# Eight-core attention and gated ConvFFN layer: last down chunks in three column parts, halo value products in pairs, turns placed among the gates

### Which function is being tuned?

```python
# one post-norm layer, x is (1, 512, 1024) float32
def trunk(x):                                  # DEPTH = 1, so layer 0 only, whose mixer is the attention
    x = layer_norm(ALPHA * x + dilated_attention(x, w_in, w_out), g[0], b[0])
    return layer_norm(ALPHA * x + conv_ffn(x, w_up, conv_w, conv_b, w_down), g[1], b[1])

def dilated_attention(h, w_in, w_out):         # 3 groups of 8 heads of 128: (window, dilation) =
    qkv = h @ w_in                             #   (128, 1), (512, 4), (2048, 16)
    q, k, v = rotary(qkv.q) * 128 ** -0.5, rotary(qkv.k), qkv.v
    o[g], lse[g] = softmax over the dilated causal window of group g, times v
    return sum_g(softmax_over_groups(lse)[g] * o[g]) @ w_out

def conv_ffn(h, w_up, conv_w, conv_b, w_down): # D_FF = 2816
    gate, val = split(h @ w_up, 2)
    conv = conv_b + sum_t(conv_w[t] * gate shifted by 2 - t tokens)   # causal, width 3
    return (silu(conv) * val) @ w_down
```

### What does the change do?

- `halo_values` runs after every second chunk, for two chunks together, and the halo's last pair after the first turn of `orow`. A third buffer `y_third` holds the inputs meanwhile (`vloc_rows` now shares its place with that buffer). In `weigh_local` both own products come ahead of both halo products.
- The last head of `halo_projection` comes ahead of the turn of `x1`, and `met_rows` of the halo in the middle of `value_up(0)`; `value_up(1)` and `value_up(2)` are no longer cut in two.
- In the feed-forward stage each `turn_up` stands behind the next chunk's `gate_up` instead of two of them behind the downs. ScalarE's and VectorE's orders follow.
- The last two down chunks go together into three other banks, in parts of 256, 128 and 128 columns; the row statistics are taken in four blocks of 128 columns.
- The second half of the first strided keys is rotated ahead of the queries.

```diff
-            vloc_rows = at("vloc_rows", [P, D])
-            y = (y_even, y_odd)
+            with ExitStack() as raw:
+                vloc_rows = sb("vloc_rows", [P, D], F32, raw)
+            y_third = at("y_third", [P, 2, H, J, RES])
+            y = (y_even, y_odd, y_third)
...
-        LAST_BANK = 2
+        LAST_BANKS, LAST_PARTS = (2, 3, 0), (slice(0, CW), slice(CW, CW + P), slice(CW + P, 2 * CW))
...
-                for v, pt in ((vloc_back[:, :], pt_back), (vloc_rows[0:ROWS, :], pt_rows)):
+                by_window = ((vloc_back[:, :], pt_back), (vloc_rows[0:ROWS, :], pt_rows))
+                for v, pt in by_window:
...
+                for v, pt in by_window:
+                    begins = pt is pt_back
...
-                halo_values(k)
+                if k % 2 == 1:
+                    halo_values(k - 1)
+                    halo_values(k)
...
+            halo_values(KT - 2)
...
-            halo_projection(range(3, H - 1))
+            halo_projection(range(3, H)).then_inc(att_ready, 1)
...
-            halo_projection([H - 1]).then_inc(att_ready, 1)
...
-            def value_up(c, halves=range(2)):
+            def value_up(c):
...
-                if halves[0] == 0:
-                    arrived(n)
-                    if c >= 2:
-                        pe.wait_ge(value_stored, c - 1)
+                arrived(n)
+                if c >= 2:
+                    pe.wait_ge(value_stored, c - 1)
...
-                for k in (k for half in halves for k in ((0, 1, 4, 5), (2, 3, 6, 7))[half]):
+                for k in (0, 1, 4, 5, 2, 3, 6, 7):
...
+                    if c == 0 and k == 2:
...
+                        met_rows(MET_HALO_BANK, square(N_MEAN4), small[:, 22:24], lnh_stats).then_inc(met_halo, 1)
...
-                if halves[-1] == 1:
-                    last.then_inc(value_ready, 1)
+                last.then_inc(value_ready, 1)
...
-                                  start=c == 0 and f == 0, stop=c == UPS - 2 and f == 1)
+                                  start=c == 0 and f == 0, stop=c == UPS - 3 and f == 1)
...
-            def down_last():
...
-                c, n = UPS - 1, AT["down", UPS - 1]
-                pe.wait_ge(hidden_ready, c + 1)
-                pe.wait_ge(last_half_in, 16)
-                arrived(n)
-                w = rows(slot(n))
-                for part in range(2):
+            def down_last(part):
...
+                cs = LAST_PARTS[part]
+                for c in (UPS - 2, UPS - 1):
+                    n = AT["down", c]
+                    pe.wait_ge(hidden_ready, c + 1)
+                    if c == UPS - 1:
+                        pe.wait_ge(last_half_in, 16)
+                    arrived(n)
+                    w = rows(slot(n))
...
-                            at_ = half * S + part * CW
-                            last = mm(bank[half * OWN:(half + 1) * OWN, LAST_BANK + part, 0:CW], hid[:, c % HIDS, f, :],
-                                      w[:, f, at_:at_ + CW], start=f == 0, stop=f == 1)
-                    last.then_inc(f_ready, 1)
+                            last = mm(bank[half * OWN:(half + 1) * OWN, LAST_BANKS[part], 0:cs.stop - cs.start], hid[:, c % HIDS, f, :],
+                                      w[:, f, half * S + cs.start:half * S + cs.stop], start=c == UPS - 2 and f == 0,
+                                      stop=c == UPS - 1 and f == 1)
+                last.then_inc(f_ready, 1)
...
             value_up(0)
-            met_rows(MET_HALO_BANK, square(N_MEAN4), small[:, 22:24], lnh_stats).then_inc(met_halo, 1)
-            value_up(1, [0])
             pe.wait_ge(varh_ready, 1)
             mm(bank[:, MET_HALO_BANK, 3:4], square(N_MEAN4), small[:, 24:25], start=True, stop=True).then_inc(met_halo, 1)
-            value_up(1, [1])
-            value_up(2, [0])
+            value_up(1)
             pe.wait_ge(lnh_done, 1)
             for j in range(2):
                 last = nc.tensor.transpose(bank[:, XT_HALO_BANK, j * P:(j + 1) * P], x1_halo[:, j * P:(j + 1) * P], ident[:, :])
             last.then_inc(x1_halo_turned, 1)
-            value_up(2, [1])
+            value_up(2)
             gate_up(0)
             gate_up(1)
             turn_up(0)
             gate_up(2)
+            turn_up(1)
             value_up(3)
             down(0)
-            turn_up(1)
-            turn_up(2)
             for a in range(3, UPS, 2):
                 if a > 3:
                     value_up(a)
                 value_up(a + 1)
                 gate_up(a)
+                turn_up(a - 1)
                 gate_up(a + 1)
+                turn_up(a)
+                down(a - LAG)
                 if a + 1 < UPS - 1:
-                    down(a - LAG)
                     down(a + 1 - LAG)
-                    turn_up(a)
-                    turn_up(a + 1)
-            turn_up(UPS - 2)
-            down(UPS - 4)
             turn_up(UPS - 1)
             down(UPS - 3)
-            down(UPS - 2)
-            down_last()
+            for part in range(len(LAST_PARTS)):
+                down_last(part)
...
             for k in range(KT):
...
-                if k >= 2:
-                    sc.wait_ge(v_done, k - 1)
+                if k >= 3:
+                    sc.wait_ge(v_done, k - 2)
...
-                    last = act_(y[k % 2][:, :, :, :, r], src, ACT.Copy)
+                    last = act_(y[k % 3][:, :, :, :, r], src, ACT.Copy)
...
+            gate(1)
             for a in range(3, UPS, 2):
-                gate(a - 2)
...
+                store_gate(a)
...
+                if a + SPLITS < UPS:
+                    high(gate0 + a + SPLITS)
...
-                for c in (a, a + 1):
-                    store_gate(c)
-                    if c + SPLITS < UPS:
-                        high(gate0 + c + SPLITS)
-            gate(UPS - 2)
+                store_gate(a + 1)
+                if a + 1 + SPLITS < UPS:
+                    high(gate0 + a + 1 + SPLITS)
+                gate(a)
...
+            rope_k(LOCALS, 1)
...
             for i in range(LOCALS + 1, STEPS):
-                rope_k(i - 1, 1)
+                if i > LOCALS + 1:
+                    rope_k(i - 1, 1)
...
             for k in range(KT):
...
-                if k >= 2:
-                    dv.wait_ge(v_done, k - 1)
+                if k >= 3:
+                    dv.wait_ge(v_done, k - 2)
...
-                    last = nc.vector.tensor_copy(y[k % 2][:, :, :, :, r], src)
+                    last = nc.vector.tensor_copy(y[k % 3][:, :, :, :, r], src)
...
-            for c in range(UPS):
-                if c >= 1:
-                    taps(c - 1)
-                if c + SPLITS < UPS:
-                    low_half(gate0 + c + SPLITS, 0)
-                if c == UPS - 1:
-                    taps(c, [0])
-                if c >= 1:
-                    hidden(c - 1)
-                if c + SPLITS < UPS:
-                    low_half(gate0 + c + SPLITS, 1)
-            taps(UPS - 1, [1, 2])
+            low(gate0 + SPLITS)
+            for c in range(2):
+                taps(c)
+                low_half(gate0 + c + 1 + SPLITS, 0)
+                hidden(c)
+                low_half(gate0 + c + 1 + SPLITS, 1)
+            for a in range(3, UPS, 2):
+                taps(a - 1)
+                if a + SPLITS < UPS:
+                    low_half(gate0 + a + SPLITS, 0)
+                hidden(a - 1)
+                taps(a)
+                if a + SPLITS < UPS:
+                    low_half(gate0 + a + SPLITS, 1)
+                hidden(a)
+                if a + 1 + SPLITS < UPS:
+                    low(gate0 + a + 1 + SPLITS)
+            taps(UPS - 1)
...
-            dv.wait_ge(down_done, UPS - 1)
+            dv.wait_ge(down_done, UPS - 2)
...
-            for part, cs in enumerate(parts):
+            for part, cs in enumerate(LAST_PARTS):
...
-                tt(z[:, cs], z[:, cs], bank[:, LAST_BANK + part, 0:CW], ALU.add).then_inc(z2_ready, 1)
+                tt(z[:, cs], z[:, cs], bank[:, LAST_BANKS[part], 0:cs.stop - cs.start], ALU.add).then_inc(z2_ready, 1)
...
-                last = nc.vector.bn_stats(small[:, 6 * part:6 * part + 6], z[:, cs])
+                for block_ in range(cs.start // P, cs.stop // P):
+                    last = nc.vector.bn_stats(small[:, 6 * block_:6 * block_ + 6], z[:, block_ * P:(block_ + 1) * P])
...
-            nc.vector.bn_aggr(small[:, 38:40], small[:, 0:12]).then_inc(ln2_stats, 1)
+            nc.vector.bn_aggr(small[:, 38:40], small[:, 0:24]).then_inc(ln2_stats, 1)
...
```

More of the change, by code:

```diff
@@ L742, in own_values @@
                     for h in hs:
-                        last = mm(own_out(h), own_rows(y[k % 2][:, g, h, :, :]), w[:, g, h * E:(h + 1) * E], start=False,
+                        last = mm(own_out(h), own_rows(y[k % 3][:, g, h, :, :]), w[:, g, h * E:(h + 1) * E], start=False,
                                   stop=k == KT - 1 and g == 1, skip_group_check=True)
@@ L750, in halo_values @@
                     for h in range(H):
```

(2 more changed lines are left out.)

### Where does the old version spend its time?

The page is one execution under the profiler, slowest core; times in us unless marked ns, Lnnn a source line. Parts: engine busy times, 40 slices in busy tenths (PEclk is TensorE's granted clock), DMA queues, the critical chain, the costliest instruction groups (busy, mean ns, idle before and its releaser), DMA issues.

```text
span 330.1 us, 6484 instructions; the slowest of 8 cores (327.8 to 330.1 us)
## 1 busy us (share of the span) xinstructions
PE 317.0 (96%) x2733; PEld 264.2 (80%) x2733; DVE 200.7 (61%) x356; ACT 117.6 (36%) x226; POOL 89.8 (27%) x55
## 2 busy tenths in 40 slices
PE   3999999999999999999999999999999999999991
PEld 3989977887888878887889988888658986876940
DVE  0234638699795997699679752222446866663344
ACT  1103436551516331561235542222710835333110
POOL 0011352949826385629364000000010000000001
PEclk9999999999999999999999999999999999999998
DMA  7999999999956153343615999999999999999001
GB/s 169 313 331 336 343 324 355 334 321 342 341 196 248 38 216 125 131 138 119 196 61 183 339 321 341 338 342 343 336 350 294 329 339 325 338 343 339 7 2 32
DMA packets 13292, 84.32 MB, mean 255 GB/s; under 512 B 1616, under 2 KB 2384, under 8 KB 4048
## 3 DMA queue, kind: packets, MB, share of 16 engines
q1 hardware_dynamic: 13184, 83.78, 75.5%
q10 hardware_dynamic: 80, 0.13, 0.1%
HBM read 83.64 MB, written 0.26 MB: 254 GB/s over the span
## 4 chain that ended last, share of the span: by engine, by line
PE 72%; issue 23%; DMA 2%; DVE 1%; POOL 0%; SPq 0%; POOLq 0%; DVEq 0%
PE bank L587 9%; PE bank L588 9%; PE bank L589 9%; PE bank L743 5%; PE bank L569 3%; PE bank L604 3%; PE bank L613 3%; PE bank L614 3%; PE bank L615 2%; PE bank L751 2%; PE bank L684 2%; PE bank L685 2%; PE bank L686 2%; PE bank L827 2%; PE bank L541 2%
## 5 line engine op out<-in xcount | busy, mean ns | idle before, releaser
L1196 DVE TENSOR_TENSOR ring_low<-ring,wh 128x1024 fp32r<-128x1024 f32 x36 | 59.9, 1692 | 18.3 <-ACT wh L1007 18.2
L1007 ACT ACTIVATE wh<-ring 128x1024 fp32r<-128x1024 f32 x54 | 54.0, 1048 | 11.7 <-DMA ring<-in_w 9.9
L1498 POOL TENSOR_TENSOR ring_low<-ring,wh 128x1024 fp32r<-128x1024 f32 x18 | 50.4, 2820 | 8.7 <-ACT wh L1007 8.7
L587 PE MATMUL bank<-inputs,wh 128*128 128x512 f32 x128 | 51.6, 403 | 0.1
L588 PE MATMUL bank<-inputs,wh 128*128 128x512 f32 x128 | 50.6, 396 | 0.0
L589 PE MATMUL bank<-inputs,ring_low 128*128 128x512 f32 x128 | 50.5, 395 | 0.0
L1512 POOL TENSOR_TENSOR krot<-krot 128x512 f32<-128x512 f32 x16 | 25.8, 1613 | 39.7 <-DVE krot L1226 39.7
L1030 ACT ACTIVATE p<-p,stats 128x128 f32<-128x128 f32 (+1 forms) x24 | 9.9, 414 | 58.3 <-DVE stats L1259 58.3
L587 PEld LDWEIGHTS bank<-inputs,wh 128*128 128x128 f32 x128 | 24.0, 188 | 6.1 <-issue 1.0
L589 PEld LDWEIGHTS bank<-inputs,ring_low 128*128 128x128 f32 x128 | 24.1, 188 | 5.9
L588 PEld LDWEIGHTS bank<-inputs,wh 128*128 128x128 f32 x128 | 24.1, 188 | 5.1
(11 more groups left out here) (185 smaller groups left out, 632.9 us busy)
## 6 DMA issues: line engine op xcount, KB each, us to landing
ring<-in_w SPq DMA_DIRECT2D x53, 1024.0 KB, 16.7
later<-in_w SPq DMA_DIRECT2D x17, 1024.0 KB, 16.5
xnat<-in_xnat SPq DMA_DIRECT2D x1, 2048.0 KB, 29.2
norms<-in_norms SPq DMA_DIRECT2D x1, 1793.0 KB, 10.9
xrest<-in_xt SPq DMA_DIRECT2D x2, 632.0 KB, 24.1
ring<-in_first SPq DMA_DIRECT2D x4, 256.0 KB, 6.1
ring<-in_w SPq DMA_DIRECT2D x2, 512.0 KB, 9.5
later<-in_w SPq DMA_DIRECT2D x2, 512.0 KB, 26.0
```

The costliest lines, as they stand in the source:

```text
L587: mm(o, high[:, k, cs], inputs[:, :, 0, k, :], start=k == 0, stop=False)
L1007: act_(wh[m % SPLITS][:, hs], slot(n)[:, hs], ACT.Copy).then_inc(high_ready, 1)
L1196: tt(slot_low(n)[:, hs], slot(n)[:, hs], wh[m % SPLITS][:, hs].bitcast(F32), ALU.subtract).then_inc(low_dve, 1)
L1498: add(slot_low(n)[:, hs], slot(n)[:, hs], wh[m % SPLITS][:, hs].bitcast(F32), ALU.subtract).then_inc(low_pool, 1)
```

### How long did it take before?

| | value |
|---|---|
| time of the profiled execution | 332.25 us |
| span of its slowest core (all: 327.8 to 330.1) | 330.1 us |
| TensorE matmul (PE) | 317.0 us busy, 96% |
| VectorE (DVE) | 200.7 us, 61% |
| ScalarE (ACT) | 117.6 us, 36% |
| GpSimd (POOL) | 89.8 us, 27% |
| granted TensorE clock of the cores | 0.992 to 0.997 of full |
| TensorE waiting for another engine or a DMA | 5.1 us for the first weights, 1.2 us for `small`, 0.4 us for `x1`, 0.3 us unexplained |

### What was expected?

The prediction took TensorE, 96% busy, to bound the kernel wherever the change acts. Its terms summed to 2.45 us saved, with small extra gains and new waits possible, giving 329.5 us, range 328.6 to 330.9.

### What happened to the run time?

Change in run time: -0.85%.

The changed kernel takes 329.18 us (median of four runs, 328.49 to 329.73) against 332.02 us for the kernel before: ratio 0.9915, 95% interval 0.9894 to 0.9936. In a second comparison, on another occasion, it was 330.26 against 332.43 us, ratio 0.9932, interval 0.9912 to 0.9952. It is faster by 2.2 to 2.8 us. All times here are medians of fast runs, without the executions of about 350 us and more in which the cores of a die had a lower granted clock; a ratio need not be the quotient of the two medians beside it.

The account below looks back on a forecast made before the run.

Parts of the forecast that it names:

- A change of tile shape: TensorE, value stage: a visit costs 0.14 us on top of 0.055 per own-value matmul; a halo visit costs 0.11 us.
- Feed-forward stage: Turns moved from between downs and values: four full-width visits and re-entries to the values vanish, about 0.28 us each, 1.1 us.
- Value stage: Halo visits drop from eight to four, saving 0.4 us; grouped local products save one own and one halo visit, 0.25 us.
- The third buffer: Value stage, buffer for weighted inputs: together with uncut values it may give a few tenths of a us more.
- the uncut value products: Value products no longer cut in two: together with the third buffer they may give a few tenths of a us more.
- First layer norm: The halo head fills TensorE's 0.37 us of idle time before x1's turn, worth about 0.35 us.
- Tail: Behind the last product: last add and statistics cover 128 columns instead of 256, nearly halving each, 0.35 us saved.
- Early key rotation: First strided keys rotated earlier: frees nothing, as TensorE does not wait there.
- The feared other side: Turns among gates tie TensorE to VectorE and ScalarE: 0.9 us wait in each of four rounds, about 333.2 us; slower: 0.06.

### Why was the prediction right, and where it was not?

The kernel got faster by 2.84 us, and the main cause is that TensorE changes less often between products in tiles of different shape. Grouping the narrow halo products of the value stage by two chunks, and putting the transposes of the feed-forward stage next to the full-width gate products, removes changes of shape and no arithmetic. With the transposes put back behind the downs, that stage grew from 62.52 to 63.66 us; with the halo products put back after every chunk, the value stage grew from 39.86 to 40.72 us. Together these are 2.0 of the 2.9 us that the trace accounts for.

**A change of tile shape costs 0.11 to 0.16 us, whatever the work in the visit.** The prediction took 0.14 us for a visit to the tiles of 64 output rows and 0.11 us for those of 32 from two group sizes of the same product. Measured: dealing the same value products out in 18 more visits cost 2.38 us, 0.13 us each, where 2.25 us was expected; the feed-forward stage, with 10 changes of shape instead of 18 up to its last turn, was 1.17 us shorter, 0.15 us for each that went; and two own products that became neighbours were 0.16 us shorter together. Placing both transposes side by side ahead of the gates, with as many changes of shape as in the changed kernel, gave 62.49 us against its 62.52, so it is the number of changes and not the neighbour of a single transpose that counts. The Trainium skill, "TensorEngine Tiling (Array Packing)", Key Properties, says that a change of tiling mode, and not of the tile alone, drains TensorE. The trace agrees: where the value products were dealt out in more visits, no wait stands between the pieces, and the first product behind each change starts 0.20 us after the last one ahead of it, against 0.055 us on average from one own product to the next.

**Feed-forward stage, predicted 1.1 us, measured 1.17.** The step, that four visits to full-width tiles and four re-entries to the values go by moving the transposes, held.

**Value stage, predicted 0.65 us, measured 0.87.** The step, fewer visits to the narrow tiles at 0.11 us each, had the price right and the count too low. Halo visits were counted, but with the halo of chunk 6 moved behind the first transpose, the own products of chunks 6 and 7 became neighbours too: 3.64 us instead of 2 x 1.90. The third buffer, of which the prediction hoped for a few tenths, gave nothing: with it kept and the halo products after every chunk, the stage took 40.72 us, as before. Nor did the uncut value products: the stretch that holds them takes 6.84 us in both kernels, as they are interrupted three times in either order.

**First layer norm, predicted 0.35 us, measured 0.33.** The number is right, the working behind it only in part. The prediction let the last halo head fill the 0.37 us for which TensorE had waited for `x1`, and counted nothing else. The head took 0.57 us behind the turn, its visit to the narrow tiles included, and all of that went, as the time from the halo products to the turn stayed at 2.30 us. In return 0.24 us came back ahead of the value products, which now follow the transposes at once and wait for ScalarE's copy. That the further 0.20 us of the head and the 0.24 us that came back nearly cancel is luck.

**Tail, predicted 0.35 us, measured 0.21, less 0.03 for the products in parts.** This term, for statistics and adds of 128 columns instead of 256, was mis-sized. The prediction halved the times with the columns, but a statistics instruction of 128 columns takes 0.29 us against 0.43 for 256, and an add 0.29 against 0.41: 0.14 and 0.12 us saved, not 0.21 each. The merge of four blocks instead of two took 0.26 us instead of 0.21.

**Early key rotation, predicted nothing, measured 0.37 us.** This step was wrong. It held that TensorE does not wait there, though the list of waits before the change had 0.3 us ahead of the first strided scores, marked "issue", a wait for which the profile shows no releaser. The timeline shows one: GpSimd's addition to the rotated keys ended at 75.78 us and the scores began at 75.88, 0.1 us later. With the rotation early the addition ended over 2 us ahead of them; put back, with nothing else altered, the stretch took 140.38 us again, against 140.02.

**The feared other side came, in part.** The prediction named transposes that tie TensorE to the other engines, 0.9 us in each of four rounds. In the first profile there was no such wait. In a repeat of the changed kernel one core of eight waited 1.05 us for a hidden part, and with the rotation put back one waited 1.2 us. Each time ScalarE had waited long, 8.6 and 8.8 us, for one gate chunk to land. The new order of the engines is not shown to be the cause: with the old order on all engines a core that waited 7.2 us for that chunk lost 0.3 us at the same place. How much of the difference between 2.84 and 2.17 us in the two comparisons is due to such waits, and how much to the scatter at the start, stays open.

The sum of the terms was 2.45 us and the time 329.5 us; the trace gives 2.92 us and the measured time is 329.18. The missed 0.37 us of the rotation and the 0.22 us too little in the value stage outweigh the 0.17 us too much in the tail. That the time came out within 0.3 us of the forecast is luck in part, as these errors have opposite signs and the start of the kernel alone scatters by over 2 us from core to core.

### What carries over to other kernels?

Where TensorE is busy all the time and its products come in tiles of several shapes, count the changes of shape: take the price from two group sizes of one product in the trace (here 0.055 us per product and 0.14 us per visit), and order independent work so that equal shapes are neighbours. A wait marked "issue" is not free time; look in the timeline for what ended just before it on another engine. Where one engine both splits incoming weights and computes what TensorE needs soon, look at several profiles for a chunk that lands late: here it delayed TensorE on some cores in some executions only.

### What did the hardware show that was not expected?

The start decides most of the scatter. From their first product to the first strided one the cores of the changed kernel's two profiles took 45.3 to 48.6 us; in the stretches behind that they agree within 0.2 us up to the feed-forward stage. Two cores of one execution, core 3 and then core 6, show two causes, a wait and a clock. First the timeline of TensorE:

```profile
8.33 6.93 PE L543 MATMUL bank<-xw,ring 128*128 128x196 f32 x24 [1.00 <-DMA ring<-in_first]
...
4.05 8.22 PE L543 MATMUL bank<-xw,ring 128*128 128x196 f32 x32 [4.05 <-DMA ring<-in_first]
```

Then two windows of core 3 and one of core 6 (window; length; busy time and instructions of PE, PEld, DVE, ACT, POOL; granted clock; DMA share; GB/s):

```profile
9.00:13.00 4.00, 4.00 (x14) 4.00 (x13) 1.67 (x2) 1.02 (x2) 0.00 (x0) 1.00 1.03 333
14.00:18.00 4.00, 4.00 (x26) 4.00 (x25) 0.00 (x0) 0.00 (x0) 0.00 (x0) 1.00 0.97 302
...
9.00:13.00 4.00, 4.00 (x26) 3.86 (x25) 0.97 (x1) 0.86 (x1) 0.00 (x0) 1.00 1.02 348
```

Busy all the time, core 3 has 14 products of the same shape between 9 and 13 us where core 6 has 26, and 26 itself from 14 us on. Its products start every 0.33 us up to 13.7 us and every 0.17 us behind that; on core 6 the same step comes at 8.8 us. That is the step from the lower to the higher of TensorE's two clock levels (1.2 and 2.4 GHz). The 1.00 in the windows ahead of it misleads, as the trace's record of the granted clock begins only with the step, at 13.8 us on core 3 and at 8.9 us on core 6.

The late step goes with a wait. Core 3 had stood idle for 1.00 us near 7 us, until its next weights landed, and core 6 had not. On nine of the 24 cores in the profile before the change and the two after it the step came after 12 us. TensorE had been idle for 0.5 to 1.5 us near 7 us on all nine, and they took 47.5 to 48.6 us to the first strided product. On fourteen others it came by 11 us, after 0.4 us of idle time at most, and they took 45.3 to 46.8 us. The last is an exception, with 1.5 us of idle time, the step at 9.2 us and 47.4 us. No run here was made to test what makes the first weights late.
